# Interleaving a chunk's stick-breaking attention with the layers of the chunk before it

**Profile.** How to read it: one execution, slowest core, us unless ns; L and a number is a source line. 1 busy time by engine, 2 the same in 40 slices (tenths; PEclk the granted TensorE clock), 3 DMA queues, 4 the chain that set the end, 5 groups by cost and what they waited for, 6 DMA issues and landing times.

```text
span 7316.8 us, 73861 instructions; the slowest of 8 cores (7274.1 to 7316.8 us)
## 1 busy us (share of the span) xinstructions
PE 5367.0 (73%) x25054; PEld 2048.2 (28%) x25054; DVE 1766.0 (24%) x2748; ACT 3277.3 (45%) x4238; POOL 318.5 (4%) x533
## 2 busy tenths in 40 slices
PE   5756678877887787776887768866687866687664
PEld 2222313321332133311332113321123411133343
DVE  1212122222231223222231222222223222223111
ACT  1311162156215822387215882158942189932132
POOL 0000000000000000000000000000000000000001
PEclk7778759876887798788887799878898888898755
DMA  6455413330332032410333103331012321022556
GB/s 154 96 140 149 141 15 124 113 74 16 122 116 67 12 107 90 114 17 10 115 120 73 15 1 124 112 79 14 8 64 102 134 23 18 1 85 101 163 130 232
DMA packets 235692, 619.74 MB, mean 85 GB/s; under 512 B 124640, under 2 KB 144416, under 8 KB 190272
## 3 DMA queue, kind: packets, MB, share of 16 engines
q0 software_dynamic: 187536, 478.29, 24.2%
q1 hardware_dynamic: 47792, 136.73, 5.2%
HBM read 615.69 MB, written 91.65 MB: 97 GB/s over the span
## 4 chain that ended last, share of the span: by engine, by line
PE 50%; ACT 21%; DMA 14%; issue 9%; DVE 5%; ACTq 0%; DVEq 0%; SPq 0%; POOLq 0%; POOL 0%
PE P L186 49%; ACT arena L207 19%; DMA slot<-wall 4%; DMA wsc<-slot 2%; DMA vp<-kvstg 2%; DMA stg<-ck 2%; DVE arena L226 2%; DVE bufA L210 1%; PE P L190 1%; ACT L207 1%; DMA slot<-wsc 1%; DMA stg<-xp 1%; DMA Vp<-vp 1%; ACT rstd L207 1%; DVE xT L217 1%
## 5 line engine op out<-in xcount | busy, mean ns | idle before, releaser
L207 ACT ACTIVATE arena<-P 128x1024 bf16<-128x1024 f32 (+6 forms) x2458 | 1979.7, 828 | 1789.8 <-PE P L186 1670.8
L186 PE MATMUL P<-bufA,slot 128*128 128x512 bf16 (+2 forms) x9104 | 1974.2, 375 | 224.7 <-DVE bufA L217 100.6
L186 PE MATMUL P<-arena,cb 128*128 128x512 bf16 (+5 forms) x3880 | 1292.4, 429 | 815.6 <-ACT arena L207 806.2
L186 PEld LDWEIGHTS P<-bufA,slot 128*128 128x128 bf16 x9104 | 841.4, 101 | 1365.3 <-issue 506.7
L210 DVE TENSOR_TENSOR arena<-arena 128x1024 bf16<-128x1024 bf16 (+4 forms) x930 | 576.9, 620 | 2024.5 <-ACT arena L207 2022.7
L207 ACT ACTIVATE arena<-arena 128x1024 bf16<-128x1024 bf16 (+4 forms) x998 | 908.0, 910 | 11.4 <-DVE arena L210 4.8
L186 PE MATMUL P<-arena,slot 128*128 128x512 bf16 (+1 forms) x3168 | 651.9, 368 | 93.5 <-DMA slot<-wall 71.2
L186 PEld LDWEIGHTS P<-arena,cb 128*128 128x128 bf16 (+1 forms) x3880 | 263.3, 103 | 1371.7 <-issue 1365.4
L210 DVE TENSOR_TENSOR arena<-arena,P 128x512 bf16<-128x512 bf16 (+1 forms) x396 | 250.1, 632 | 1110.5 <-PE P L186 1101.4
L186 PE MATMUL P<-arena,Vp 128*64 128x512 bf16 (+2 forms) x2496 | 427.3, 379 | 73.4 <-DMA Vp<-vp 73.3
L186 PE MATMUL P<-qT,KT 64*128 64x512 bf16 (+2 forms) x2496 | 409.2, 361 | 39.9 <-ACT kvstg L222 29.2
(11 more groups left out here) (63 smaller groups left out, 1583.6 us busy)
## 6 DMA issues: line engine op xcount, KB each, us to landing
slot<-wsc POOLq DMA_DIRECT2D x280, 1024.0 KB, 5.2
slot<-wsc POOLq DMA_DIRECT2D x128, 704.0 KB, 4.5
slot<-wall POOLq DMA_DIRECT2D x37, 1024.0 KB, 8.6
wsc<-slot SPq DMA_DIRECT2D x35, 1024.0 KB, 4.3
stg<-ck SPq DMA_DIRECT2D x64, 384.0 KB, 3.1
stg<-xp SPq DMA_DIRECT2D x32, 512.0 KB, 4.0
yp<-stg SPq DMA_DIRECT2D x32, 512.0 KB, 2.7
Vp<-cv POOLq DMA_DIRECT2D x12, 960.0 KB, 9.8
```

What stands on the lines that cost most here:

```text
L186: return self.add("pe", lambda e: e.matmul(out.ap, lhsT.ap, rhs.ap, start=start, stop=stop, **kw), reads=[lhsT, rhs] + ([] if start else [ ...
L207: return self.add("act", lambda e: e.activation(out.ap, in_.ap, func, **kw), reads=reads, writes=writes)
```

**Starting point.**

| | before |
|---|---|
| time, median of 2 runs (lowest, highest) | 7449.38 us (7358.15, 7540.62) |
| profiled execution: its own time | 7318.3 us |
| profiled execution: span of the slowest core | 7316.8 us |
| busy: TensorE, ScalarE, VectorE | 5367.0 us (73%), 3277.3 us (45%), 1766.0 us (24%) |
| chain that ended last, by engine | PE 50%, ACT 21%, DMA 14%, issue 9%, DVE 5% |
| in that chain: slot<-wall, wsc<-slot | 4%, 2% |
| activation-table loads on ScalarE | 104, mean 1283 ns, 133.4 us |
| transposes of x and of cached keys (identf, stg) | 680, 164.0 us busy |
| mean granted TensorE clock, slowest core | 0.803 |

**Reference program.**

```python
def stick_breaking(q, k, v, q_pos, k_pos):
    z = einsum('bqhd,bkhd->bhqk', q, k) * SB_SCALE
    causal = k_pos[None, :] < q_pos[:, None]
    log_keep = where(causal, log_sigmoid(-z), 0.0)
    log_rest = cumsum(log_keep, axis=3, reverse=True) - log_keep
    a = where(causal, exp(log_sigmoid(z) + log_rest), 0.0)
    return einsum('bhqk,bkhd->bqhd', a, v)

def swiglu(h, w_gate, w_up, w_down):
    return (silu(h @ w_gate) * (h @ w_up)) @ w_down

for l in range(2):            # D_MODEL 1024, 12 heads of 64, D_FF 2816
    h = rmsnorm(y, g_mix[l])
    # layer 0: stick-breaking attention; layer 1: spatial gating (gelu)
    o, q_mem = mixer(h)
    m = memory_attention(q_mem, mk, mv)       # softmax over 256 tokens
    y = y + concatenate([o, m]) @ w_out[l]
    y = y + swiglu(rmsnorm(y, g_ffn[l]), w_gate[l], w_up[l], w_down[l])
y = rmsnorm(y, g_final)
```

**Change tried.** Phases after attention become generators that yield an estimate of their own time after each small piece of work. `interleave` builds the instruction streams by taking turns between attention of chunk s (3.4 for a step) and all later phases of chunk s-1, whose estimates count 2.5 times; when attention has ended the rest follows alone. Projections of chunk s+1 stay by themselves between two such stretches. Attention keeps to PSUM banks 0 to 4 (one score buffer instead of two, one output bank instead of two), the rest takes banks 5 to 7. x of a chunk is loaded a second time. Attention's tiles get an SBUF area of their own, with one tile where X and a had two each; one weight slot, one V buffer and one staging tile go. Loads of V are issued later in the step list. In the sample part, memory keys and values are loaded after attention.

```diff
-    kvstg = [... for i in range(3)]
-    NSLOT = 4
+    kvstg = [... for i in range(2)]
+    NSLOT = 3
-    Vp = [... for i in range(3)]
+    Vp = [... for i in range(2)]
+    attT_ap = sbt("attT", [128, 5120], BF16)
+    catS_ap = sbt("catS", [128, 2, 6, 512], BF16)
+    qm0_ap = sbt("qm0", [128, 2, 2, 512], BF16)
...
     def run_chain(steps):
         n = len(steps)
         for i in range(n + 3):
-            j2 = i - 2
+            j, j2, j3 = i - 1, i - 2, i - 3
+            if 0 <= j3 < n:
+                # V matmul of step j3 (was last), then its "post"
...
             if 0 <= j2 < n:
                 # suffix-sum matmul of step j2
...
-            if i < n:
-                # score matmul of step i into P[i % 2]
             if 0 <= j < n:
                 # E = exp(scores of step j)
...
+            if i < n:
+                # score matmul of step i into P[0]
...
+            yield 3.4
...
     def out_proj_residual(n, base, cat_fn=None):
...
                 S.tt("dve", xT(oc, oc + 1, 0, n), xT(oc, oc + 1, 0, n), pb, ALU.add)
+                yield 2.2
...
     def ffn(n, gi, base_gu, base_dn):
         rmsnorm(n, gi)
+        yield 2.0
         for i in range(11):
             sl = wget(P_PASS + base_gu + i)
             for k in range(2):
...
                 fm_mm(pg, sl, 8, 512, k * 128, lambda c: bA(c, c + 1, 0, n), n)
-                fm_mm(pu, sl, 8, 512, 256 + k * 128, lambda c: bA(c, c + 1, 0, n), n)
                 sg = TK(sg_t[f % 2].ap[:, 0:n], sg_t[f % 2].keys)
                 S.act(sg, pg, AF.Silu)
+                yield 2.1
+                bu = nb()
+                pu = bank(bu, n)
+                fm_mm(pu, sl, 8, 512, 256 + k * 128, lambda c: bA(c, c + 1, 0, n), n)
                 S.tt("dve", actT(f, n), sg, pu, ALU.mult)
+                yield 2.1
         for oc in range(8):
...
             for f in range(22):
                 S.mm(pb, wv(sl, 22, 128, f, 0, 128), actT(f, n), start=(f == 0), stop=(f == 21))
+                if f in (7, 14):
+                    yield 2.0
...
+    def post_gen(s):
+        yield from load_x(xp[s * 512:(s + 1) * 512, :], blocks4)
+        yield from mem_attention(...)
+        yield from out_proj_residual(512, PASS_L0_OUT, cat_fn=...)
+        yield from ffn(512, G_FFN0, PASS_L0_GU, PASS_L0_DN)
+        yield from layer1_mix(512, blocks4)
+        yield from mem_attention(...)
+        yield from out_proj_residual(512, PASS_L1_OUT)
+        yield from ffn(512, G_FFN1, PASS_L1_GU, PASS_L1_DN)
+        yield from final_out(512, blocks4, yp[s * 512:(s + 1) * 512, :])
+
+    def interleave(ga, gb, scale_b=2.5):
+        ta = tb = 0.0
+        a_alive = b_alive = True
+        set_banks([5, 6, 7])
+        while a_alive or b_alive:
+            if a_alive and (not b_alive or ta <= tb):
+                try:
+                    ta += next(ga)
+                except StopIteration:
+                    a_alive = False
+                    set_banks(range(8))
+            else:
+                try:
+                    tb += next(gb) * scale_b
+                except StopIteration:
+                    b_alive = False
+        set_banks(range(8))
+
+    proj(0)
     for s in range(NST):
+        if s >= 1:
+            interleave(prompt_attention(s), post_gen(s - 1))
+        else:
+            drain(prompt_attention(s))
+        if s + 1 < NST:
+            proj(s + 1)
+    drain(post_gen(NST - 1))
```

More of the change, by code:

```diff
@@ L346, in build @@
     stg = [TK(sbt("stg%d" % i, [128, 1024], F32), ["stg%d" % i]) for i in range(2)]
-    kvstg = [TK(sbt("kvstg%d" % i, [128, 512], F32), ["kvstg%d" % i]) for i in range(3)]
-    NSLOT = 4
+    kvstg = [TK(sbt("kvstg%d" % i, [128, 512], F32), ["kvstg%d" % i]) for i in range(2)]
+    NSLOT = 3
     slots = [TK(sbt("slot%d" % i, [128, 4096], BF16), ["slot%d" % i]) for i in range(NSLOT)]
-    Vp = [TK(sbt("Vp%d" % i, [128, 4096], BF16), ["Vp%d" % i]) for i in range(3)]
+    Vp = [TK(sbt("Vp%d" % i, [128, 4096], BF16), ["Vp%d" % i]) for i in range(2)]
+    attT_ap = sbt("attT", [128, 5120], BF16)
+    catS_ap = sbt("catS", [128, 2, 6, 512], BF16)
+    qm0_ap = sbt("qm0", [128, 2, 2, 512], BF16)
     cb = TK(sbt("cb", [128, NCST], BF16), ["cb"])
@@ L358, in build @@
     mvp_t = TK(sbt("mvp_t", [128, 2, 2, 256], BF16), ["mvp_t"])
-    mkTs = TK(sbt("mkTs", [128, 2, 2, 2, 256], BF16), ["mkTs"])
-    mvs_t = TK(sbt("mvs_t", [128, 2, 2, 2, 256], BF16), ["mvs_t"])
+    mkTs = TK(attT_ap[:, 0:2048].rearrange("p (a b c d) -> p a b c d", a=2, b=2, c=2, d=256), [("tz", z) for z in range(0, 4)])
+    mvs_t = TK(attT_ap[:, 2048:4096].rearrange("p (a b c d) -> p a b c d", a=2, b=2, c=2, d=256), [("tz", z) for z in range(4, 8)])
     kTnew = TK(sbt("kTnew", [128, 6, 32], BF16), ["kTnew"])
@@ L370, in build, with set_banks, nbpair, catS @@
     bank_rr = [0]
+    bank_set = [list(range(8))]
+    def set_banks(lst):
+        bank_set[0] = list(lst)
+        bank_rr[0] = 0
     def nb():
-        b = bank_rr[0]
-        bank_rr[0] = (b + 1) % 8
-        return b
+        bs = bank_set[0]
+        b = bs[bank_rr[0] % len(bs)]
+        bank_rr[0] = (bank_rr[0] + 1) % len(bs)
+        return b
+    def nbpair():
+        bs = bank_set[0]
+        for _ in range(len(bs) + 1):
+            b = bs[bank_rr[0] % len(bs)]
+            bank_rr[0] = (bank_rr[0] + 1) % len(bs)
+            if b % 2 == 0 and (b + 1) in bs:
+                if bs[bank_rr[0] % len(bs)] == b + 1:
+                    bank_rr[0] = (bank_rr[0] + 1) % len(bs)
+                return b
+        raise AssertionError("no bank pair")
+    def catS(par, c0, c1, a=0, b=512):
+        return TK(catS_ap[:, par, c0:c1, a:b] if c1 - c0 > 1 else catS_ap[:, par, c0, a:b], [("catS", par, c) for c in range(c0, c1)])
+    def qm0v(par, c, a, b, p0=0, p1=128):
+        return TK(qm0_ap[p0:p1, par, c, a:b], [("qm0", par, c)])
     def xT(c0=0, c1=8, a=0, b=512):
@@ L428, in build @@
     piece_seq = [(P_MEMKV, 4096), (P_MEMKV + 1, 4096)]
-    for _ in range(NST + 1):
-        piece_seq += pass_seq()
+    _ps = pass_seq()
+    _in, _rest = _ps[0:5], _ps[5:]
+    piece_seq += _in
+    for _s in range(NST):
+        if _s >= 1:
+            piece_seq += _rest
+        if _s + 1 < NST:
+            piece_seq += _in
+    piece_seq += _rest
+    piece_seq += _in + _rest
     wstate = {"issued": 0, "next": 0}
@@ L495, in next_kvstg @@
         i = kv_rr[0]
-        kv_rr[0] = (i + 1) % 3
+        kv_rr[0] = (i + 1) % 2
         return kvstg[i]
@@ L537, in tok_mm, with attv @@
             dst_fn(bi, pb, nbk)
[L539 to L542, removed]
+            yield 0.26 * 8 * (hi - lo) / 512.0
+    def attv(off, n):
+        return TK(attT_ap[:, off:off + n], [("tz", z) for z in range(off // 512, (off + n - 1) // 512 + 1)])
+    E_t = [attv(i * 1024, 1024) for i in (0, 1)]
+    sp_t = [attv(2048 + i * 1024, 1024) for i in (0, 1)]
+    Xa_t = attv(4096, 1024)
+    S2B, U2B, OBK = 0, 1, 4
     def v2(t, nk, ncol, q0=0, q1=None):
@@ L553, in run_chain @@
         for i in range(n + 3):
-            j2 = i - 2
+            j, j2, j3 = i - 1, i - 2, i - 3
+            if 0 <= j3 < n:
+                s = steps[j3]
+                nk = s["nk"]
+                for (out, lhsT, h, aq0, aq1) in (s["av_fn"]() if "av_fn" in s else s["av_mms"]):
+                    S.mm(out, lhsT, v1(Xa_t, nk, h, aq0, aq1), start=False, stop=True, skip=True)
+                if s.get("post"):
+                    s["post"]()
             if 0 <= j2 < n:
@@ L560, in run_chain @@
                 for h in (0, 1):
-                    S.mm(TK(P[2][:, h, q0:q1], [("ps", 4 + h)]), TK(Mt.ap[0:nk, :], Mt.keys),
+                    S.mm(TK(P[U2B][:, h, q0:q1], [("ps", 2 * U2B + h)]), TK(Mt.ap[0:nk, :], Mt.keys),
                          v1(sp_t[j2 % 2], nk, h, q0, q1), start=False, stop=True, skip=True)
-            if i < n:
[L564 to L570, removed]
             if 0 <= j < n:
                 s = steps[j]
-                Sb = (0, 1)[j % 2]
                 nk, q0, q1 = s["nk"], s["q0"], s["q1"]
-                Sv = TK(P[Sb][0:nk, :, q0:q1], [("ps", Sb * 2), ("ps", Sb * 2 + 1)])
+                Sv = TK(P[S2B][0:nk, :, q0:q1], [("ps", 2 * S2B), ("ps", 2 * S2B + 1)])
                 S.act(v2(E_t[j % 2], nk, 512, q0, q1), Sv, AF.Exp)
@@ L579, in run_chain @@
                     S.tt("dve", ev, ev, mask, ALU.mult)
+            if i < n:
+                s = steps[i]
+                if s.get("pre_s"):
+                    s["pre_s"]()
+                for (h, q0, q1, lhsT, rhs) in s["s_mms"]:
+                    S.mm(TK(P[S2B][0:s["nk"], h, q0:q1], [("ps", 2 * S2B + h)]), lhsT, rhs)
             if 0 <= j2 < n:
@@ L591, in run_chain @@
                 nk, q0, q1 = s["nk"], s["q0"], s["q1"]
-                S.tt("dve", v2(a_t[j2 % 2], nk, 512, q0, q1), v2(E_t[j2 % 2], nk, 512, q0, q1),
-                     v2(X_t[j2 % 2], nk, 512, q0, q1), ALU.mult)
+                S.tt("dve", v2(Xa_t, nk, 512, q0, q1), v2(E_t[j2 % 2], nk, 512, q0, q1),
```

(128 more changed lines are left out.)

62 lines of the change are left out of this document (11 added, 51 removed).

**Estimate beforehand.** Attention was taken as ScalarE-bound, gated layers as TensorE-bound. Pairs gain almost nothing; -120, -80 and -100 us stand against +60, +30 and +200 us, a sum near zero from a profiled 7318 us: 7330 us, range 7060 to 7650.

**Effect.** The kernel now needs 10.2% more time.

The changed kernel is slower: 8099.82 us median (8044.65 to 8250.74, 11 runs) against 7477.61 us (7314.4 to 7556.47, 10 runs) for the one before. The ratio is 1.102, with a 95% interval of 1.098 to 1.107. The profiled execution took 8159.65 us, with a granted clock of 0.782 on its slowest core; in six others, of 8044.65 to 8099.82 us, the slowest core had 0.79 to 0.80, so that its clock is a little lower than the kernel's usual one.

What follows compares the result with a forecast made beforehand.

Steps and rivals of the forecast that it cites:

- What bounds each kind of work alone: Before the change: attention bound by ScalarE, 2.90 us from step to step; gated layers by TensorE, 3.45 us per 16 matmuls.
- A gate-and-up pair with its three attention steps takes about 13 us: Interleaved gated layers: ScalarE 12.1 us with two table loads, about 1 us of matmuls not covered; apart 12.4 us.
- Output and down projections gain 0.7 us per chunk: Projections inside attention, without table loads: about 165 chunks of 1.6 to 1.7 us, each covered by some 0.7 us, -120 us.
- The low clock costs 200 us: TensorE in mixed work: at 1.2 GHz a pair with its steps needs over 18 us; granted clock 0.84 to 0.88; +200 us.
- Second load of x and the single banks, +90 us: Added costs of the new buffers: second load of x +60 us, single output bank +30 us.
- The first pass gives -100 us: First pass, whose weight loads are on the chain of waits: about -100 us.
- RMSNorm and memory attention give -80 us: RMSNorm and memory attention together: about -80 us.
- The strongest way to the slower side, 7650 us: ScalarE, in order, stands behind interleaved chunks and table loads: 1.5 us more per pair, 1 us per other chunk; about 7650 us.

**Why the prediction was wrong.**

It forecast 7330 us and no clear change; the kernel takes 8100 us, 10% more than before. The main cause is that SiLU and GELU, laid between the exponentials of attention, bring some 340 more activation-table loads, and that these stand in series with the attention step and leave TensorE idle long enough for its granted clock to fall. With exponentials in place of SiLU and GELU in the mixed stretches alone, the kernel took 7239 to 7303 us; with the loads put back beside the same values, 8009 us. The place of the chunk in the step is the second cause: moved ahead of the score matmul, with all loads kept, the kernel took 7481 and 7572 us, and with the loads gone as well 6702 and 6724 us.

- **What bounds each kind of work alone: right.** ScalarE bounds attention at 2.90 us per step, and TensorE the gated layers at 3.45 us per pair.
- **A gate-and-up pair with its three attention steps takes about 13 us: wrong, and the first step that failed.** The sum took the two table loads as ScalarE work that runs while TensorE does the gate's matmuls. But the first load started only when the matmuls were done: in a step read from the trace ScalarE idled 2.06 us, and then loaded for 1.28 us, worked for 0.60 us and loaded for 1.28 us. Three steps with a pair have a median of 17.4 us, against 12.2 us for three steps of 2.90 us and 3.45 us apart. Without the loads they took 12.45 us, so that even then interleaving gained nothing at this place. With the loads, but with TensorE's gaps filled with useless matmuls, they took 15.1 us. So two loads cost 2.7 us per pair, and the lower clock behind the gap 2.3 us. As an estimate, the 147 pairs inside attention at 5.2 us each make 760 us, about the size of the whole loss. The sum had another slip: its own 0.6 us per pair (13 less 12.4), some 85 us over 140 pairs, was left out.
- **Output and down projections gain 0.7 us per chunk: wrong.** A step with eight matmuls costs 4.46 us, which is 1.56 us over 2.90, of 1.73 us alone: 0.17 us is covered. TensorE's idle 1.04 us of a step in the kernel before did not lie where the chunk was put. The chunk stood ahead of the V and suffix-sum matmuls, and the second exponential waits for the latter. Ahead of the score matmul the same step took 3.46 us, with the loads kept or gone, so that 1.2 us was covered.
- **The low clock costs 200 us: wrong in its premise.** The sum took the clock as it was, 0.84 to 0.88. In the mixed stretch of chunk 7 it was 0.79, because each gate step leaves TensorE idle for about 3.4 us: right after such a gap the clock was 0.52, and eight matmuls took 3.25 us instead of 2.27. The attention step with the up chunk, which comes next, took 6.33 us in the median, and 4.47 us once the gaps were filled. That filling, 1764 useless matmuls, gave 7782 and 7866 us at a clock of 0.85 and 0.83, about 250 us less, with the gate step as long as before. Without the loads the clock of the stretch was 0.91. That is why taking away 480 us of loads gave back some 820 us.
- **Second load of x and the single banks, +90 us: about right.** The changed kernel with attention and later layers one after the other took 1.4% more than the kernel before, about 100 us.
- **The first pass gives -100 us: not seen.** The changed kernel has chunk 0 and attention 1 behind it at about 1081 us, when the first rows of y go out; the kernel before ends attention 1 at about 1077 us.
- **RMSNorm and memory attention give -80 us: open.** No run looks at them alone.
- **The strongest way to the slower side, 7650 us: the right mechanism, too small.** It named ScalarE standing in order behind chunks and loads, at 1.5 us more per pair than the 13 us. It was 4.4 us more.

As an account of the loss, some 750 us: the buffers and the second load of x cost about 100 us, by the run that wasn't interleaved. Interleaving without the loads gives back about 170 us from there (7239 to 7303 us against 7401 to 7477). Putting the loads back costs about 750 us (8009 us against 7239 to 7303): 490 us is the length of the 380 loads, and the other 260 us are about what filling TensorE's gaps gave back. That makes some 680 us. The kernel with the loads put back is itself 35 to 90 us faster than the changed kernel's 8045 to 8100 us; why stays open.

**What to carry to other kernels.**

Before two phases are laid into each other, ask for each added chunk which instruction of each in-order queue stands behind it and what that one releases; idle time counts only at the place where the chunk goes. Functions of two activation tables in one interleaved stream cost two loads at each change of stream, in series, so group them, or write one with the functions of the other's table (not tried here). Read the granted clock of a mixed stretch beside its steps: an idle gap on TensorE is paid once as a wait and again in the matmuls behind it.

**What the runs showed of the hardware that was not expected.**

A table load didn't start under the wait of the activation that needed it: its row in the changed kernel shows ScalarE idle for 2.06 us behind TensorE's matmuls and then the load of 1.28 us. The load back followed the SiLU at once, at 6255.78 us, and the next exponential followed it at 6257.08 us.

In attention steps that differ only in them, two loads cost 2.7 us (7.67 us with them, 4.96 us without), little more than twice 1.283 us. The Trainium skill, in "ScalarE: Activation LUTs", section "What ACT_TABLE_LOAD costs", gives 1283 ns for the load, with which the trace agrees, and 1380 ns more for a drain at every switch, which these steps don't show.

More work on TensorE made the kernel faster: 1764 further matmuls in its gaps raised the granted clock of the slowest core from 0.79 to 0.80 (0.782 in the profiled execution) to 0.846 and took 3% off the time. The eight matmuls behind a gap bring it out: at 0.52 to 0.65 they took 3.25 us, at 0.81 2.27 us. The Trainium skill, in "TensorE: Matmul & The Clock Gate", section "Part 1: The HAM clock gate (the "warmup" mystery)", says that the clock is throttled by default and activity releases the throttle; the run with the filled gaps agrees.
